# Memory attention with turned results: values stationary, weights scaled before their transpose, four score banks; and three moved steps around it

## The diff under test

In the memory attention: the scores of the four heads go to four banks; the first head's scores are put inside the last query unit. VectorE scales the weights in place by the reciprocal sums (`mem_weigh`) before they are transposed. The product with the values has the values stationary and the transposed weights moving, so that it comes out turned, and is split from its banks directly. `turn(6 * l + 4)`, the 16 transposes of `mixed`, and the division on the way to `mixed` are gone; the last head's product lies inside the first unit of `w_mo`. Three steps move elsewhere: VectorE's split of unit 14 from before the low halves of the normed memory to behind them (two of these also go ahead of the forget gates' logits), ScalarE's eviction of a key-value chunk (`evict(9)`) from step 9 of the heads to step 12, and the transpose of head 2's weights into the unit of step 3.

```diff
+MEM_BANKS = (4, 5, 0, 1)
@@ turn_bank
+            if tn % 6 == 4:
+                return 2 + g
@@ ScalarE, steps of the mixer's heads
-                    if s == 9:
-                        evict(9)
...
+                    if s == ITEMS:
+                        evict(9)
@@ ScalarE, memory attention
+                mem_exps(0)
+                mem_exps(1)
+                keep_mp(0)
+                mem_exps(2)
+                keep_mp(1)
+                mem_exps(3)
+                keep_mp(2)
+                mem_hi(0)
+                keep_mp(3)
+                mem_hi(1)
+                mem_hi(2)
                 splits(n0 + 30, n0 + 31)
+                mem_hi(3)
@@ VectorE, input projection and normed memory
-                    split(n0 + 4 + 2 * c)
+                    if c < 5:
+                        split(n0 + 4 + 2 * c)
...
+                turn_lo(6 * l + 1, lambda k: 32 + 8 * l + k, range(2))
                 dve.wait_ge(fl_done, l + 1)
...
-                turn_lo(6 * l + 1, lambda k: 32 + 8 * l + k)
+                turn_lo(6 * l + 1, lambda k: 32 + 8 * l + k, range(2, KT))
+                split(n0 + 14)
@@ VectorE, memory attention
+                def mem_weigh(i):
+                    dve.wait_ge(mexpd, MEM_HEADS * l + i + 1)
+                    link(dve.reciprocal(einv[:, i, :], esum[:, i, :]))
+                    for tt in range(TT):
+                        w = mem_p(i)[:, tt, :]
+                        ins = dve.tensor_scalar(w, w, einv[:, i, tt:tt + 1], None, ALU.mult)
+                    ins.then_inc(mem_weighed, 1)
+
+                splits(n0 + 28, n0 + 29)
+                mem_max(0)
+                mem_max(1)
+                mem_weigh(0)
+                mem_max(2)
+                mem_weigh(1)
+                mem_max(3)
+                mem_weigh(2)
+                mem_weigh(3)
+                mem_lo(0)
+                splits(n0 + 29, n0 + 30)
+                mem_lo(1)
+                mem_lo(2)
                 splits(n0 + 30, n0 + 31)
+                mem_lo(3)
@@ TensorE, steps of the mixer's heads
-                                                      between={3: lambda: scores(item_maps(N_DIFF)[0]),
+                                                      between={3: lambda: (scores(item_maps(N_DIFF)[0]), turn_p(2)),
...
-                    if 1 <= s <= ITEMS:
+                    if 1 <= s <= ITEMS and s != 3:
                         turn_p(s - 1)
@@ TensorE, memory attention
+                def turn_mp(i):
+                    pe.wait_ge(mem_weighed, MEM_HEADS * l + i + 1)
...
+                def mem_pv(i):
+                    pe.wait_ge(mp_kept, MEM_HEADS * l + i + 1)
+                    for j in range(2):
+                        for b in range(2):
+                            c = D + i * MEM_HD + j * P
+                            ins = pe.matmul(ps[:, turn_bank(6 * l + 4, i), j * SEQ:(j + 1) * SEQ], kv[:, b, c:c + P],
+                                            mem_pt(i)[:, b * SEQ:(b + 1) * SEQ], start=b == 0, stop=b == 1)
+                    ins.then_inc(turned, 1)
...
-                            to_q(b + 7, 1, 1)
+                            to_q(b + 7, 1, 1, between=lambda: mem_scores(0))
...
-                turn(6 * l + 4)
+                mem_scores(1)
+                mem_scores(2)
+                turn_mp(0)
+                mem_scores(3)
+                turn_mp(1)
+                mem_pv(0)
+                turn_mp(2)
+                mem_pv(1)
+                turn_mp(3)
+                mem_pv(2)
```

More of the change, by code:

```diff
@@ L251, in trunk @@
         mscored, mmax, mexpd = sem("mscored"), sem("mmax"), sem("mexpd")
-        mp_turned, mp_kept, mpv_done, mpv_taken = sem("mp_turned"), sem("mp_kept"), sem("mpv_done"), sem("mpv_taken")
+        mp_turned, mp_kept, mem_weighed = sem("mp_turned"), sem("mp_kept"), sem("mem_weighed")
         silu_done, gated, g_turned = sem("silu_done"), sem("gated"), sem("g_turned")
@@ L634, in keep_mq, with mem_exps, keep_mp, mem_hi @@
                                    scale=1.0 / math.sqrt(MEM_HD)).then_inc(acc_free, 1)
+                def mem_exps(i):
+                    act.wait_ge(mmax, MEM_HEADS * l + i + 1)
+                    for tt in range(TT):
+                        ins = act.activation(mem_p(i)[:, tt, :], ps[:, MEM_BANKS[i], tt * SEQ:(tt + 1) * SEQ], ACT.Exp,
+                                             bias=negmax[:, i, tt:tt + 1], scale=stat[:, 3 * l + 1, 6 + tt:7 + tt],
+                                             accum_out=esum[:, i, tt:tt + 1])
+                    ins.then_inc(mexpd, 1)
+                def keep_mp(i):
+                    act.wait_ge(mp_turned, MEM_HEADS * l + i + 1)
+                    if i >= 2:
+                        act.wait_ge(turned, 4 * (6 * l + 4) + i - 1)
+                    act.activation(mem_pt(i), ps[:, 6 + i % 2, :], ACT.Copy).then_inc(mp_kept, 1)
+                def mem_hi(i):
+                    turn_hi(6 * l + 4, lambda k: 64, (i,))
                 keep_mq(0)
@@ L1170, in _ @@
                 norm(3 * l + 1)
[L1172 to L1188, removed]
@@ L1189, in _, with mem_max @@
-                turn_lo(6 * l + 4, lambda k: 64)
+                def mem_max(i):
+                    dve.wait_ge(mscored, MEM_HEADS * l + i + 1)
+                    link(dve.tensor_reduce(negmax[:, i, :], ps[:, MEM_BANKS[i], :].rearrange("p (t n) -> p t n", t=TT),
+                                           AX.X, ALU.max))
+                    dve.scalar_tensor_tensor(out=negmax[:, i, :], in0=negmax[:, i, :], scalar=-1.0,
+                                             in1=stat[:, 3 * l + 1, 6:8], op0=ALU.mult, op1=ALU.mult).then_inc(mmax, 1)
@@ new lines, in mem_weigh, with mem_lo @@
+                def mem_weigh(i):
+                    dve.wait_ge(mexpd, MEM_HEADS * l + i + 1)
+                    link(dve.reciprocal(einv[:, i, :], esum[:, i, :]))
+                    for tt in range(TT):
+                        w = mem_p(i)[:, tt, :]
+                        ins = dve.tensor_scalar(w, w, einv[:, i, tt:tt + 1], None, ALU.mult)
+                    ins.then_inc(mem_weighed, 1)
+                def mem_lo(i):
+                    turn_lo(6 * l + 4, lambda k: 64, range(2 * i, 2 * i + 2))
@@ L1505, in turn @@
                 if which in (1, 2):
-                    pe.wait_ge(source_ready, 3 * l + which)
+                    pe.wait_ge(source_ready, 2 * l + which)
                 for g in groups:
@@ L1517, in turn @@
                         pe.wait_ge(pv_taken, ITEMS * l + N_DIFF + 4 * (g - 1))
[L1518 to L1521, removed]
                     if g >= 2 and (which in (3, 5) or tn == 0):
@@ L1759, in _, with mem_scores @@
                         scores(item_maps(6)[0])
+                def mem_scores(i):
+                    if i % 2 == 0:
+                        pe.wait_ge(acc_free, a0 + 13 + i // 2)
+                    for tt in range(TT):
+                        for b in range(2):
+                            ins = pe.matmul(ps[:, MEM_BANKS[i], tt * SEQ:(tt + 1) * SEQ],
+                                            qkt[:, 8 + 2 * i + b, tt * P:(tt + 1) * P], mem_kt(2 * i + b),
+                                            start=b == 0, stop=b == 1)
+                    ins.then_inc(mscored, 1)
+                def turn_mp(i):
+                    pe.wait_ge(mem_weighed, MEM_HEADS * l + i + 1)
+                    if i >= 2:
+                        pe.wait_ge(mp_kept, MEM_HEADS * l + i - 1)
+                    for b in range(2):
+                        for tt in range(TT):
+                            c = (2 * b + tt) * P
+                            ins = pe.transpose(ps[:, 6 + i % 2, c:c + P], mem_p(i)[:, tt, b * P:(b + 1) * P], ident[:, :])
+                    ins.then_inc(mp_turned, 1)
+                def mem_pv(i):
+                    pe.wait_ge(mp_kept, MEM_HEADS * l + i + 1)
+                    for j in range(2):
+                        for b in range(2):
+                            c = D + i * MEM_HD + j * P
+                            ins = pe.matmul(ps[:, turn_bank(6 * l + 4, i), j * SEQ:(j + 1) * SEQ], kv[:, b, c:c + P],
+                                            mem_pt(i)[:, b * SEQ:(b + 1) * SEQ], start=b == 0, stop=b == 1)
+                    ins.then_inc(turned, 1)
                 def half_turns(tn, b, after=True):
-                    unit(b, 0, 0, tn=tn - 1, between=(lambda: turn(tn - 1, (3,))) if tn % 6 == 3 else None)
+                    unit(b, 0, 0, tn=tn - 1, between=(lambda: turn(tn - 1, (3,))) if tn % 6 == 3 else lambda: mem_pv(3))
                     unit(b + 1, 1, 0, tn=tn - 1)
@@ L1786, in _ @@
                 half_turns(6 * l + 3, n0 + U_OUT)
[L1789 to L1821, removed]
```

## The program it belongs to

```python
def memory_cross_attention(h, mem_n, w_q, w_kv, w_o):
    B, S, _ = h.shape
    q = (h @ w_q).reshape(B, S, MEM_HEADS, MEM_HEAD_DIM)      # 4 heads of 256
    k, v = jnp.split(mem_n @ w_kv, 2, axis=-1)
    ...
    s = jnp.einsum('bqhd,bmhd->bhqm', q, k).astype(jnp.float32) * MEM_SCALE
    p = jax.nn.softmax(s, axis=-1).astype(v.dtype)
    o = jnp.einsum('bhqm,bmhd->bqhd', p, v).reshape(B, S, D_MODEL)
    return o @ w_o
```

## Baseline

| what | value |
|---|---|
| time, median | 1669.86 us |
| the profiled execution: its time, its span | 1669.87 us, 1668.1 us |
| TensorE busy | 1645.5 us (99%) |
| VectorE busy | 1292.9 us (78%) |
| ScalarE busy | 1065.0 us (64%) |
| TensorE's share of the chain that ended last | 94% |
| granted TensorE clock, mean | 0.997 |
| mean DMA rate | 276 GB/s |

### Profiler output for the unedited kernel

The page is one execution under the profiler, slowest core; times in us unless marked ns, Lnnn a source line. Parts: engine busy times, 40 slices in busy tenths (PEclk is TensorE's granted clock), DMA queues, the critical chain, the costliest instruction groups (busy, mean ns, idle before and its releaser), DMA issues.

```text
span 1668.1 us, 20306 instructions
## 1 busy us (share of the span) xinstructions
PE 1645.5 (99%) x8222; PEld 1382.1 (83%) x8222; DVE 1292.9 (78%) x1322; ACT 1065.0 (64%) x1025; POOL 123.5 (7%) x181
## 2 busy tenths in 40 slices
PE   9999999999999999999999999999999999999997
PEld 7897988888889798888888888888888888888885
DVE  6766555444656755898989988988989998988987
ACT  5546445434435745777777777777777777777775
POOL 0000000000000000011111111111111111111110
PEclk9999999999999999999999999999999999999999
DMA  9732535555653253599999999999999999999993
GB/s 322 263 110 75 175 124 181 190 188 176 208 196 127 77 177 126 183 369 376 363 365 380 325 361 375 363 368 378 315 376 374 358 373 359 336 372 375 362 372 152
DMA packets 150993, 460.63 MB, mean 276 GB/s; under 512 B 10544, under 2 KB 13296, under 8 KB 150896
## 3 DMA queue, kind: packets, MB, share of 16 engines
q1 hardware_dynamic: 105296, 284.42, 47.4%
q0 software_dynamic: 45328, 174.60, 28.5%
q10 hardware_dynamic: 272, 0.30, 0.1%
HBM read 458.24 MB, written 1.05 MB: 275 GB/s over the span
## 4 chain that ended last, share of the span: by engine, by line
PE 94%; DVE 3%; ACT 2%; issue 1%; POOL 0%; DVEq 0%; ACTq 0%; POOLq 0%
PE ps L1497 29%; PE ps L1499 28%; PE ps L1498 28%; PE ps L1963 1%; DVE w_lo L849 1%; PE ps L1529 1%; PE ps L1707 1%; PE ps L1819 1%; PE ps L1797 1%; ACT w_hi L469 1%; PE ps L1914 0%; PE ps L1915 0%; PE ps L1669 0%; PE ps L1925 0%; PE ps L1924 0%
## 5 line engine op out<-in xcount | busy, mean ns | idle before, releaser
L849 DVE TENSOR_TENSOR w_lo<-raw,w_hi 128x2048 fp32r<-128x2048 f32 x431 | 984.0, 2291 | 231.5 <-ACT w_hi L469 229.7
L469 ACT ACTIVATE w_hi<-raw 128x2048 fp32r<-128x2048 f32 x431 | 826.8, 1919 | 384.3 <-PE ps L1499 374.2
L1497 PE MATMUL ps<-w_hi,x_hi 128*128 128x512 f32 (+1 forms) x1020 | 397.6, 390 | 0.9 <-DVE x_lo L867 0.9
L1499 PE MATMUL ps<-w_hi,x_lo 128*128 128x512 f32 (+1 forms) x1020 | 394.2, 386 | 0.0
L1498 PE MATMUL ps<-w_lo,x_hi 128*128 128x512 f32 (+1 forms) x1020 | 393.7, 386 | 0.0
L1497 PE MATMUL ps<-w_hi,xe_hi 128*128 128x512 f32 x896 | 352.0, 393 | 0.9 <-DVE w_lo L849 0.9
L1499 PE MATMUL ps<-w_hi,xe_lo 128*128 128x512 f32 x896 | 349.1, 390 | 0.0
L1498 PE MATMUL ps<-w_lo,xe_hi 128*128 128x512 f32 x896 | 348.7, 389 | 0.0
L1497 PEld LDWEIGHTS ps<-w_hi,x_hi 128*128 128x128 f32 x1020 | 191.6, 188 | 42.8 <-issue 4.2
L1499 PEld LDWEIGHTS ps<-w_hi,x_lo 128*128 128x128 f32 x1020 | 191.6, 188 | 39.3
L1498 PEld LDWEIGHTS ps<-w_lo,x_hi 128*128 128x128 f32 x1020 | 191.8, 188 | 37.2
(11 more groups left out here) (258 smaller groups left out, 1196.0 us busy)
## 6 DMA issues: line engine op xcount, KB each, us to landing
raw<-w_e SPq DMA_DIRECT2D x171, 1024.0 KB, 7.8
raw<-w_e POOLq DMA_DIRECT2D x165, 1024.0 KB, 7.9
raw<-w_ff SPq DMA_DIRECT2D x33, 1024.0 KB, 5.0
raw<-w_in SPq DMA_DIRECT2D x22, 1024.0 KB, 5.9
raw<-w_mkv SPq DMA_DIRECT2D x16, 1024.0 KB, 5.1
raw<-w_out SPq DMA_DIRECT2D x8, 1024.0 KB, 5.0
raw<-w_mq SPq DMA_DIRECT2D x8, 1024.0 KB, 5.0
raw<-w_mo SPq DMA_DIRECT2D x8, 1024.0 KB, 5.1
```

Of the source, the lines that this page charges most:

```text
L469: act.activation(w_hi[:, n % SPLIT, :], raw[:, n % RAW, :], ACT.Copy).then_inc(hi_split, 1)
L849: dve.tensor_tensor(w_lo[:, n % SPLIT, :], raw[:, n % RAW, :], w_hi[:, n % SPLIT, :].bitcast(F32), ALU.subtract).then_inc(lo_split, 1)
L1497: pe.matmul(o, xh, wh, start=first, stop=False, **kw)
L1499: return pe.matmul(o, xl, wh, start=False, stop=last, **kw)
```

## Measured

New time over old: 0.992, so faster.

The kernel after takes 1657.05 us (median of 4, 1656.82 to 1657.39) against 1669.88 us before (median of 4, 1668.14 to 1670.9): a ratio of 0.992, 95% interval 0.9905 to 0.9935, 12.8 us faster.

What follows compares the result with a forecast made beforehand. The prediction took TensorE to bound the kernel, busy for 99% of the span where the change acts. It summed 5.3 + 1.8 + 1.6 + 0.8 = 9.5 us, giving 1660.4 us, with a range of 1657.8 to 1664.5 us.

Steps and rivals of the forecast that it cites:

- memory attention: Memory attention of each layer: removed transposes with their wait, and the first head's wait, give 2.64 us, 5.3 us in both.
- the move of ScalarE's eviction: `evict(9)`, ahead of a copy TensorE awaits in the heads: moving it gives up to 2.0 us, less 0.4 us, 1.6 us.
- The wait for `x_lo`: At each layer's normed memory, behind VectorE's split of unit 14: moving that split behind the low halves gives 1.8 us.
- Head 4's wait: TensorE's wait for head 4's exponentials: head 2's earlier transpose frees the probability buffer sooner, giving 0.8 us.
- the 16 transposes of `mixed` and the wait behind them: In each layer's memory attention: this TensorE work and wait disappear, 2.15 us a layer.
- Head 0's wait: Memory attention, first head's exponentials: 0.49 us a layer should go, since its scores start earlier, inside the query unit.
- The way to the other side: VectorE's reciprocal and scalings stall TensorE about 1.5 us at each of eight heads, giving 1672 us; chance of slower 0.02.
- The moved eviction's cost at its new place: `evict(9)` now stands ahead of the high halves of `mixed`: 0.4 us taken back from its gain.

## Afterwards

### Why the prediction missed its range

The main cause of the measured 12.8 us is TensorE time that went one for one, since TensorE is on 94% of the chain: in the traces 7.3 us of its busy time (above all 16 transposes a layer and a stretch at half clock) and 5.5 us of its waits are gone, between spans that differ by 12.5 us. Its parts, over both layers: the new form of the memory attention 6.3 us (that part alone: 1663.32 against 1669.59 us), the three moved steps 6.4 us (these alone: 1663.15 us). The forecast of 9.5 us had the direction of every part but left one term out, the granted clock, and had others wrong in size. 3.3 us were missing: 1.4 us of clock, and 1.8 us in four terms that were mis-sized (waits +1.2 us, memory attention +0.9 us, eviction -0.3 us).

**The granted clock was left out of the sum: about 1.4 us.** The forecast priced the move of ScalarE's eviction (1.00 us, right ahead of a copy that TensorE waits for) by the wait alone: 2.0 us back, 0.4 us lost again. With that move alone the kernel took 1666.84 us, 2.75 us less. In the traces the move is worth 0.65 us in layer 1, which ran at full clock before and after, and 2.06 us in layer 0; the 1.4 us between them is the clock. Against those executions of the kernel before that had the highest mean clock (about 1668.4 us) the move gave 1.6 us, so the clock's part of the medians is 1.2 to 1.4 us. In the kernel before, TensorE waited 0.43 us and then 1.02 us for two such copies, the second held up by the eviction, with small products between; 0.9 us behind the second wait its granted clock fell from 1.00 (2.4 GHz) to 0.50 (1.2 GHz), from about 153.2 to 156.6 us. In the kernel after, only one wait of 0.44 us is left there, and the clock stays at 1.00. With the eviction put back into the kernel after, the 1.02 us wait and the half clock were both back, and it took 1660.45 us, 3.4 us more; in its profiled execution the stretch was twice as long. Why the same two waits in layer 1 brought no fall stays open. The row of the granted clock on the profile's page shows 9 in every slice, because a slice is 42 us long; over 10 us the stretch shows as 0.83, over 2 us as 0.50. The Trainium skill, page "TensorE: Matmul & The Clock Gate", section "What's actually happening", says that the array runs at 1.2 or 2.4 GHz and that activity is what releases the throttle; the windows here show these two levels. The Trainium skill's section "A second HAM failure mode: psum-queue depth-cycling" on the same page tells of a kernel in which short but frequent idle times between groups of matmuls made the clock swing between its two levels. This case agrees as far as it goes: the clock fell where no wait was over 1.02 us.

**Waits were priced at their listed idle time, and are worth more: 1.2 us in both layers.** The wait for `x_lo` at the normed memory is listed with 0.91 us in layer 1, and its end came 1.15 us earlier when VectorE's split of unit 14 went behind the low halves (two of which also went ahead of the forget gates' logits; no run parts the two). Head 4's wait is listed with 0.40 us, and between the places on both sides of it 0.77 us were gained (no run moved head 2's transposes alone). The records overlap: a matmul of 128x256 is shown with 0.28 us but the next one starts 0.12 us later. Where TensorE waits, the last record's tail is counted as busy and covers part of the wait, so the bracket shows the wait less that tail. The Trainium skill, page "TensorE: Matmul & The Clock Gate", section "Step-by-step: what each phase is for", says that one matmul's drain is hidden by the next one's fill, and that an isolated one can't hide it; the 0.28 us record against the 0.12 us spacing agrees. For head 4 this explains about 0.2 of the extra 0.37 us; the rest wasn't isolated. The eviction's wait went the other way: listed with 1.02 us, it gave back 0.92 us in layer 1, because 0.61 us still lie between the starts on both sides of it (567.09 and 567.70 us) against 0.33 us at the next head, a rest that the list doesn't name.

**The memory attention was forecast at 2.64 us a layer and gave 3.09 us.** Removing the 16 transposes of `mixed` and the wait behind them account for 2.15 us, as forecast. Head 0's wait, listed with 0.49 us, was 0.66 us: from the start of the two scored heads to head 0's transposes it took 208.83 - 204.72 = 4.11 us before, and takes 3.45 us with the weighing left out. 0.15 us of it stays for the weighing. A gap of 0.21 us ahead of head 3's transposes, which the list of waits doesn't name, went too. Some 0.2 us stay unassigned.

**One reason was wrong though its number was not.** The forecast said that head 0's wait goes because its scores start earlier, inside the query unit. With these scores back behind the unit the kernel took 1657.14 us, the same as after (1657.05 us). Head 0's exponentials can't start before ScalarE has copied the second half of the queries, and that needs the last query unit. What has changed is the cover: before, the two alternating banks let TensorE score two heads (16 records) ahead of head 0's transposes, now it scores three (24 records, which took 5.34 us in a row with the scores put back). TensorE's wait of 0.49 us did not return. That the two more banks are what allows it follows from the program's order; no run gave one part without the other.

**The way to the other side was harmless.** The forecast feared that scaling the weights on VectorE would stall TensorE for up to 1.5 us at every head. With reciprocals and scaling left out the kernel took 1656.67 us, only 0.4 us less for all eight heads, about the spread of its executions: VectorE's scaling of a head (0.62 us and a reciprocal of 0.16 us) lies beside TensorE's scores and products.

**The moved eviction's cost at its new place was taken about right.** It went in front of the high halves of `mixed`, for which 0.4 us in both layers were taken off; a new wait stands there, listed with 0.28 us in each layer and costing 0.27 us of layer 1's lead. The moved eviction as a whole gave 0.65 us in layer 1 against the 0.8 us of the forecast.

### What to carry to other kernels

On a kernel that TensorE bounds, look at the granted clock in windows of 2 us around every cluster of short waits, not at its mean: here the removal of two waits of 1.0 us gave 2.75 us, because about half of it was clock. Estimate a removed wait from the distance between the starts of the instructions on both sides of it, less their usual spacing, rather than from the listed idle time: for the normed memory that is 2.44 - 1.29 = 1.15 us, which is what was gained. It is an estimate, not a rule: the eviction's wait comes to 1.2 us by the distance and gave 0.92 us, because part of it stayed, and head 4's to 0.56 us and gave 0.77 us. And before crediting an earlier start, follow the chain from the other end: what else must the consumer wait for?

### What the runs showed of the hardware

Two waits of 0.43 and 1.02 us, with about 1.2 us of small products and transposes between them, were followed by a fall from 2.4 to 1.2 GHz in some places and not in others: the same rows in layer 1 ran at full clock in the profiled execution. The moment of the fall varied too. In the kernel before it came 0.9 us behind the second wait and lasted 3.4 us. With the eviction put back into the kernel after, the first two products behind the second wait were already slow (0.69 us against 0.43 us), and the stretch lasted about 6.8 us.

The executions agree. The kernel before, run fifteen times, fell into groups about 1.3 us apart whose mean clocks were 0.998, 0.997 and 0.995; in nine further executions three took 1673.7 to 1674.2 us at 0.993 to 0.994. The two variants with the eviction at its old place spread over 1.4 us each (1662.4 to 1663.8 and 1660.0 to 1661.4 us). With the eviction moved, no kernel spread over more than 0.9 us: the eviction moved alone stayed within 0.6 us over ten executions, and the kernel after within 0.6 us over four. So taking away the wait removed not only time but spread.
